# Names multiplied by way of PSUM, a head's search moved into the first turn, and earlier loads for the last stage of a decoder layer with PEER experts

## Chip, cores and metric

The kernel runs on one core of one Trainium2 chip. The metric is the device time of one execution in microseconds, taken as the median of several runs; one further execution was profiled. TensorE (PE, with its weight loads PEld), VectorE (DVE), ScalarE (ACT) and GpSimd (POOL) work from queues of their own; SyncE (SP) issues most transfers, ScalarE stores z and the gates, GpSimd gathers rows by index. They wait for one another through semaphores, all written by hand.

## What is computed

One decoder layer over 1024 tokens of width 1024, all in float32. Retention heads and sliding-window attention come first, with an output projection and a layer norm; they give h. Then comes the PEER feed-forward, which most of the time goes to:

```
q = (h @ w_pq).reshape(T, 8, 2, 128)                 # 8 heads, two halves
s = einsum('thpd,hpkd->thpk', q, sub_keys)           # 128 scores a half
s1, i1 = top_k(s[:, :, 0], 16); s2, i2 = top_k(s[:, :, 1], 16)
cand = s1[..., :, None] + s2[..., None, :]           # 256 sums
cand_idx = i1[..., :, None] * 128 + i2[..., None, :]
top_s, pos = top_k(cand, 16); idx = cand_idx at pos  # 16 experts a head
g = softmax(top_s)
a = gelu(h . u_tab[idx]) * g                         # 128 experts a token
y = sum over them of a * v_tab[idx]                  # tables of 16384 x 1024
out = layer_norm(2**0.25 * h + y)
```

## The kernel before

The 1024 tokens are 8 blocks of 128. The work goes in five stages: `project` (x by w_in), `attend`, `score` (queries and scores; beside it the search of heads 0 to 6 of blocks 0 and 1), `experts_in` and `experts_out`. Each product of float32 matrices is made of three in fp32r: a high part (ScalarE), a low part (the rest, subtracted by GpSimd or VectorE).

**`experts_in`.** TensorE multiplies all 128 tiles of u (128 experts each) with the tokens of blocks 3 to 7 and stores the products, z. For blocks 0, 1 and most of block 2 no such product is made: their 320 rows of u a token are gathered by index by GpSimd (`gather`, a ring of 6 tiles of 128 x 1024, 4 ahead) and multiplied by h on VectorE (`dot`, L1360). The stage is written out as 8 turns (s) of 32 slots (k); a slot is half a tile of z. `PER_TURN` says how many gathered rows each turn takes, `own_rows` spreads them over its slots; `DOT_BLOCKS` is the order of the blocks, 0, 2, 1. In an even slot ScalarE makes u_hi of the next tile (L857) and GpSimd then u_lo (L861); gathers stand behind u_lo in GpSimd's queue.

In the slots 0 to 27 of turns 0 to 5 VectorE searches block s + 2 (`top_piece`): for each of 8 heads one piece for each side (16 best of 128 scores, by MAX8, FIND_INDEX8 and MATCH_REPLACE8 in `top16`), one for the pairs (`pairs`: 80 candidate sums in four operations, L788, then `top16` on them), and for two heads together `decode` (L804 to L811: which row and column a best sum came from) and `names` (L818: a one-hot of 2 x 32 x 16 elements; L822: its product with the indices of the sides, top_i, in two operations of 512 elements; L824: the sum over it). In slot 28 `gates` divides the exponentials (ScalarE's `exp`, in slot 27) by their sum, and `keep_picked` writes the experts' numbers for the gathers. From turn 2 on a gate matrix of 128 x 128 for each token is made: VectorE's one-hots (`make_hot`, L1348, from iota in the PSUM tensor `near`), ScalarE's scaling (L1220), TensorE's product (L1188), ScalarE's evacuation into g_sb and a store to `gates`. Turns 6 and 7 have no search.

Head 7 of blocks 0 and 1, the only one that `score` leaves over, is searched ahead of turn 0: both blocks' sides and pairs, then decode, names, gates and keep_picked for block 0, then for block 1. ScalarE's two exps stand in slots 1 and 3. GpSimd issues the first four gathers in slot 4 when block 0 is kept; the first dot is in slot 6.

**`experts_out`.** For each of 32 rounds (r) of 4 tiles, z and gates are loaded (`load_z`, two buffers: the first is in `room` and is filled at the end of `experts_in`, the second is z_in1, g_in1), gelu and product give a, split in a_hi and a_lo (L1598, L1711), and TensorE adds a times v (L1568 to L1570) for the six blocks 2 to 7 into pairs of PSUM banks. v comes through two tiles v_raw (`load_v`) and is split (L1603, L1733). VectorE empties banks into y (L1726, L1728). Beside it the rows of v (and 64 of u) for blocks 0 and 1 are gathered in a ring of four (L1638) and added (L1694). For round 0, v's first two tiles are already loaded; SyncE's queue then reads: v's other two tiles of round 0, z and gates of round 1, h for blocks 3 to 6 (2 MB), h for blocks 0 and 1 (`rows_here`), v of round 1, the rest of h. VectorE's list for round 1 takes the blocks in the order of `made`: splitting v, emptying a bank, product, a_lo, and after the second block `start_block(0)` (L1685, L1686: y of block 0 scaled), for which it waits for rows_here.

## Time and profile before

| | us |
|---|---|
| three runs, median (lowest, highest) | 3035.75 (3030.55, 3037.25) |
| the profiled execution | 3034.71 |
| its span, first to last instruction | 3032.9 |
| busy in the span: PE, DVE, ACT, POOL | 2833.3, 2353.9, 1172.3, 1160.3 |
| granted TensorE clock, mean over the span | 0.973 of full |
| turn 0 of `experts_in` begins | 720.7 |
| TensorE's last product of `experts_in` ends | 1938 |

Times in the rows are microseconds from the span's start unless marked ns. A share of busy time over the whole span says little here, since the stages have different limits; the rows take the stages apart. Matmuls overlap, and their busy time counts overlap once. "Idle before" a row is the time that its engine stood still ahead of it, with what ended the wait.

### The profile page before, as it was taken

To read this page: it belongs to the slowest core of one execution; us is meant where nothing else is said; L and a number is where in the kernel's file an instruction comes from. 1 tells how busy PE (TensorE), PEld (TensorE's weight loads), DVE (VectorE), ACT (ScalarE), POOL (GpSimd) and SP (SyncE) were. 2 spreads that over 40 slices of the span, in tenths; PEclk is the share of its full clock that TensorE was granted. 3 is DMA by queue.
4 is the path that set the end of the run, shared out by engine and by line. 5 is a ranking of instruction groups with operands and counts; after the bars stand their busy time and mean duration, and the time that the engine had idled before them with its cause. 6 is when DMAs were issued, how large, how long until landed. Compare 5 with 4: busy or idle time off the path is not lost. (4 is left out here: it accounts for less than half of the span.)

```text
span 3032.9 us, 42916 instructions
## 1 busy us (share of the span) xinstructions
PE 2833.3 (93%) x15866; PEld 2540.8 (84%) x15866; DVE 2353.9 (78%) x4726; ACT 1172.3 (39%) x2223; POOL 1160.3 (38%) x878
## 2 busy tenths in 40 slices
PE   8997998999789999899999999879999999999998
PEld 7886886888789988888988999868888888888886
DVE  6125774567999998989898777378888888888887
ACT  3112332222122566656665768333233233333331
POOL 4113220002466544444444665233443444444441
PEclk9998999999899999999999999989999999999999
DMA  5214222223788777676777999789999999999991
GB/s 188 102 65 150 87 85 90 70 85 128 244 286 287 259 248 251 243 266 245 272 258 263 366 370 374 263 307 321 331 325 319 326 332 311 327 335 314 332 321 70
DMA packets 311484, 744.31 MB, mean 245 GB/s; under 512 B 22528, under 2 KB 136448, under 8 KB 308096
## 3 DMA queue, kind: packets, MB, share of 16 engines
q1 hardware_dynamic: 190976, 307.68, 30.8%
q0 software_dynamic: 92160, 335.59, 30.6%
q10 hardware_dynamic: 28160, 98.58, 8.1%
q8 instruction: 113, 1.85, 0.2%
q14 instruction: 75, 0.61, 0.1%
HBM read 623.26 MB, written 118.49 MB: 245 GB/s over the span
## 5 line engine op out<-in xcount | busy, mean ns | idle before, releaser
L1568 PE MATMUL y_ps<-v_hi,a_hi 128*128 128x512 f32 x1536 | 601.5, 392 | 27.5 <-DVE a_lo L1711 20.1
L1569 PE MATMUL y_ps<-v_lo,a_hi 128*128 128x512 f32 x1536 | 600.7, 391 | 0.0
L1570 PE MATMUL y_ps<-v_hi,a_lo 128*128 128x512 f32 x1536 | 600.7, 391 | 0.0
L861 POOL TENSOR_TENSOR u_lo<-u_raw,u_hi 128x1024 fp32r<-128x1024 f32 x128 | 307.8, 2404 | 618.5 <-ACT u_hi L857 618.1
L1178 PE MATMUL z_first<-hT_hi,u_hi 128*128 128x384 f32 x1024 | 360.5, 352 | 42.2 <-POOL u_lo L861 39.1
L1638 POOL DMA_INDIRECT v_rows<-in_v,room x176 | 235.8, 1340 | 343.1 <-DVE y L1694 325.2
L1568 PEld LDWEIGHTS y_ps<-v_hi,a_hi 128*128 128x128 f32 x1536 | 290.2, 189 | 89.0 <-DVE a_lo L1711 20.7
L1179 PE MATMUL z_first<-hT_lo,u_hi 128*128 128x384 f32 x1024 | 350.7, 342 | 0.0
L1180 PE MATMUL z_first<-hT_hi,u_lo 128*128 128x384 f32 x1024 | 350.0, 342 | 0.0
L1569 PEld LDWEIGHTS y_ps<-v_lo,a_hi 128*128 128x128 f32 x1536 | 290.2, 189 | 60.3
L1570 PEld LDWEIGHTS y_ps<-v_hi,a_lo 128*128 128x128 f32 x1536 | 290.0, 189 | 60.4
L1220 ACT ACTIVATE hot_g<-hot,gT 128x128 f32<-128x128 f32 x768 | 244.5, 391 | 213.4 <-DVE hot L1348 207.7
L1178 PE MATMUL z_rest<-hT_hi,u_hi 128*128 128x256 f32 x1024 | 297.1, 290 | 0.0
L1180 PE MATMUL z_rest<-hT_hi,u_lo 128*128 128x256 f32 x1024 | 289.6, 283 | 0.0
L1179 PE MATMUL z_rest<-hT_lo,u_hi 128*128 128x256 f32 x1024 | 289.6, 283 | 0.0
L1694 DVE SCALAR_TENSOR_TENSOR y<-v_rows,a_rows,y 128x1024 f32<-128x1024 f32 x176 | 225.7, 1282 | 63.2 <-DMA v_rows<-in_v,room 59.0
L1188 PE MATMUL g_ps<-hot_g,hot 128*128 128x128 f32 x1536 | 212.6, 284 | 64.2 <-ACT hot_g L1220 59.9
L1603 ACT ACTIVATE v_hi<-room 128x1024 fp32r<-128x1024 f32 x128 | 135.8, 1061 | 324.7 <-DMA room<-in_v 320.9
L1348 DVE TENSOR_TENSOR hot<-near,iT 128x1024 f32<-128x1024 f32 x192 | 233.7, 1221 | 33.9 <-PE g_ps L1188 33.5
L1188 PEld LDWEIGHTS g_ps<-hot_g,hot 128*128 128x128 f32 x1536 | 197.5, 197 | 73.3 <-ACT hot_g L1220 66.0
L1178 PEld LDWEIGHTS z_first<-hT_hi,u_hi 128*128 128x128 f32 x1024 | 200.0, 195 | 44.3 <-POOL u_lo L861 40.9
L1360 DVE CUSTOM_DVE_ANT_0 room<-room,h_ps 128x1024 f32<-128x1024 f32 x161 | 196.4, 1220 | 28.0 <-DMA room<-in_u,room 16.5
(213 smaller groups left out, 6033.0 us busy)
## 6 DMA issues: line engine op xcount, KB each, us to landing
u_raw<-in_uT SPq DMA_DIRECT2D x128, 512.0 KB, 4.5
room<-in_v SPq DMA_DIRECT2D x128, 512.0 KB, 7.1
gates<-g_sb ACTq DMA_DIRECT2D x24, 2048.0 KB, 9.8
z<-z_sb ACTq DMA_DIRECT2D x128, 320.0 KB
g_in<-gates SPq DMA_DIRECT2D x16, 1536.0 KB, 18.6
room<-gates SPq DMA_DIRECT2D x15, 1536.0 KB, 19.1
room<-z SPq DMA_DIRECT2D x16, 1280.0 KB, 7.7
z_in<-z SPq DMA_DIRECT2D x16, 1280.0 KB, 7.9
```

What stands on the lines that cost most here:

```text
L861: self.nc.gpsimd.tensor_tensor(self.u_lo[e][:], self.u_raw[e][:], self.u_hi[e][:].bitcast(F32), ALU.subtract).then_inc(self.u_lo_in[e], 1)
L1178: nc.tensor.matmul(o, u_hi[e][:, k], hT_hi[:, k, cols], start=(k == 0), stop=False)
L1179: nc.tensor.matmul(o, u_hi[e][:, k], hT_lo[:, k, cols], start=False, stop=False)
L1180: last = nc.tensor.matmul(o, u_lo[e][:, k], hT_hi[:, k, cols], start=False, stop=(k == KT - 1))
L1188: last = nc.tensor.matmul(g_ps[g][:, t], hot[g][:, 1, t], hot1_g[g][:, t], start=True, stop=True)
L1220: last = nc.scalar.activation(hot1_g[g][:, t], hot[g][:, 0, t], ACT.Copy, scale=gT[:, t0 + t:t0 + t + 1])
L1348: nc.vector.tensor_tensor(hot[g][:], bc(bc(iota_ps, 1, 4), 1, 2), bc(iT[:, :, t0:t0 + 4], 3, NK), ALU.is_equal).then_inc(hot_in[g], 1)
L1568: nc.tensor.matmul(o, ah, v_hi[p][:, i, c], start=(opens(r, s) and i == 0), stop=False)
L1569: nc.tensor.matmul(o, ah, v_lo[p][:, i, c], start=False, stop=False)
L1570: last = nc.tensor.matmul(o, al, v_hi[p][:, i, c], start=False, stop=(closes(r, s) and i == GROUP - 1))
L1638: nc.gpsimd.indirect_dma_start(out=rows_in[i % RING][:], out_offset=None, in_=d["u"] if table == "u" else d["v"].rearrange("a b c -> (a b) ...
L1694: nc.vector.scalar_tensor_tensor(y[:, b], rows_in[i % RING][:], a_rows[:, b, slot:slot + 1], y[:, b], ALU.mult, ALU.add).then_inc(row_used, 1)
```

## The change

It has three parts.

1. *By way of PSUM.* In `experts_in`, `pairs` first copies the 16 best scores of side 0 into `near`, behind iota, and the four sums read them there. `names` is split in `match` (L818 of before) and `weigh`; `weigh` copies the 64 indices into `near` and makes one product of 1024 elements instead of two of 512. In `score` nothing changes.
2. *The last head.* Only block 0's last head is searched ahead of turn 0. Block 1's goes into slots 28 to 31 of turn 0, its gates and keep_picked into slot 0 of turn 1, and ScalarE's exp for it into slot 31 of turn 0. The first dot moves from slot 6 to 8, the first four gathers are issued in slots 4 to 7 instead of all in slot 4. `PER_TURN` goes from 40, 40, 34, 34, 34, 34, 60, 44 to 34, 40, 34, 34, 34, 34, 62, 48.
3. *Round 1 loaded early.* One SBUF region, `late`, holds by turns what used to have tensors of their own: inputs of `project` and `attend`, then one-hots, their scaled copies, iT, gT, kept and one g_sb of `experts_in`, then z_in1, g_in1 and two tiles of 1024 of `experts_out`. SyncE loads these at the end of `experts_in`: gates and z of round 1, and v's tiles 2 and 3 of round 0. The two tiles serve in the gather ring afterwards (the third gather waits until they are split). `load_v(1)` moves ahead of the load of h for blocks 0 and 1; GpSimd no longer waits for z and gates of round 1 before its first gather.

The core of the diff (the moves into `late` of the first two stages are left out):

```diff
+def carve_late(room, *shapes):
+
+    ends = list(itertools.accumulate([int(np.prod(shape)) for shape in shapes], initial=0))
+    return [part(room.late[:, a:b], shape) for a, b, shape in zip(ends, ends[1:], shapes)]
...
+        self.late = sb("late", [P, 62 * P])
+        self.z_in1, self.g_in1, *self.late_rows = carve_late(
+            self, (GROUP, ZT), (DT // GT, GROUP * GT), (D,), (D,))
...
-    def pairs(self, link, b, h):
+    def pairs(self, link, b, h, near=None):
...
+        first_side = self.top[:, 0]
+        if near is not None:
+            first_side = near[:, NK:NK + TOPK]
+            link(nc.vector.tensor_copy(first_side, self.top[:, 0]))
         for first, n, wide in self.KEPT:
             part = self.cand[:, at:at + n * wide].rearrange("p (a c) -> p a c", c=wide)
-            last = nc.vector.tensor_tensor(part, bc(self.top[:, 0, first:first + n], 2, wide),
+            last = nc.vector.tensor_tensor(part, bc(first_side[:, first:first + n], 2, wide),
                                            bc(self.top[:, 1, 0:wide], 1, n), ALU.add)
...
+    def weigh(self, link, b, two, near=None):
...
+        if near is not None:
+            top_i = near[:, NK + TOPK:NK + 5 * TOPK].rearrange("p (a h c) -> p a h c", a=2, c=TOPK)
+            link(nc.vector.tensor_copy(top_i, self.top_i[:, b % 2, :, hs]))
+            pick = self.pick[:].rearrange("p a (h k) c -> p (a h) k c", k=TOPK)
+            link(nc.vector.tensor_tensor(pick, pick, bc(top_i.rearrange("p a h c -> p (a h) c"), 2, TOPK), ALU.mult))
...
-    PER_TURN = [40, 40, 34, 34, 34, 34, 60, 44]
+    PER_TURN = [34, 40, 34, 34, 34, 34, 62, 48]
...
-            first, end = 6 if s == 0 else 0, 3 * SLOTS // 4 if s == TB - 1 else SLOTS
+            first, end = 8 if s == 0 else 0, 3 * SLOTS // 4 if s == TB - 1 else SLOTS
...
+                        for e in range(2):
+                            sp.wait_ge(z_stored[e], 16 * 4)
+                        sp.dma_start(ahead.g_in1[:], gates[:, :, GROUP * GT:2 * GROUP * GT]).then_inc(ahead.z1_here, 16)
+                        sp.dma_start(ahead.z_in1[:], d["z"].rearrange("n e t -> e n t")[:, GROUP:2 * GROUP]
+                                     ).then_inc(ahead.z1_here, 16)
+                        for e in range(2):
+                            sp.dma_start(ahead.late_rows[e], d["v"][2 + e]).then_inc(ahead.late_v_here[e], 16)
...
-                        if s == 0 and k in (1, 3):
-                            act.wait_ge(gaps, k // 2 + 1)
-                            tk.exp(k // 2).then_inc(exps, 1)
+                        if s == 0 and k == 1:
+                            act.wait_ge(gaps, 1)
+                            tk.exp(0).then_inc(exps, 1)
...
+                        if s == 0 and k == SLOTS - 1:
+                            act.wait_ge(gaps, 3)
+                            tk.exp(1).then_inc(exps, 1)
...
-                            for i in range(EARLY):
-                                gather(i)
+                        if s == 0 and 4 <= k < 4 + EARLY:
+                            gather(k - 4)
...
+                def last_head(b, n):
+                    if n < 2:
+                        tk.side(link, n, b, PH - 1, tk.s_cp[:, b, n])
+                    elif n == 2:
+                        tk.pairs(link, b, PH - 1, near)
+                        tk.gaps(b).then_inc(gaps, 1)
+                        tk.decode(link, b, Q - 1)
+                    else:
+                        tk.match(link)
+                        tk.weigh(link, b, Q - 1, near)
...
+                            if s == 0 and k >= TOPK_SLOTS:
+                                last_head(1, k - TOPK_SLOTS)
+                            if s == 1 and k == 0:
+                                v.wait_ge(exps, 3)
+                                tk.gates(link, 1)
+                                keep_picked(1)
...
-        rows_in = ahead.rows + [sb(f"v_rows{i}", [P, D]) for i in range(RING - len(ahead.rows))]
+        rows_in = ahead.rows + [sb("v_rows", [P, D])] + ahead.late_rows
...
-                load_v(0, first=2)
-                load_z(1)
                 load_h(slice(GB + 1, TB - 1), cycled_here)
+                load_v(1)
                 load_h(slice(0, GB), rows_here)
-                load_v(1)
                 load_h(slice(GB, GB + 1), held_here)
...
-                        pool.wait_ge(z_here[1], 32)
                         for k in range(EARLY):
+                            if k == 2:
+                                pool.wait_ge(v_lo_in[0], 2)
+                                pool.wait_ge(v_lo_in[1], 2)
                             gather(k)
```

Three pieces of the engines' order show it. First VectorE in `experts_in`, ahead of turn 0, from block 0's decode on: `ab` holds rows and columns, `room` the one-hot and its product, `found` the names. Before:

```order
L811 TENSOR_TENSOR ab<-ab,past 128x32
L818 TENSOR_TENSOR room<-ab,places 128x1024
L822 TENSOR_TENSOR room<-room,top_i 128x512 x2
L824 TENSOR_REDUCE found<-room 128x2x32
L833 TENSOR_REDUCE gap_sum<-gap_e 128x8
```

Now:

```order
L824 TENSOR_TENSOR ab<-ab,past 128x32
L830 TENSOR_TENSOR room<-ab,places 128x1024
L839 CAST near<-top_i 128x64
L841 TENSOR_TENSOR room<-room,near 128x1024
L847 TENSOR_REDUCE found<-room 128x2x32
L856 TENSOR_REDUCE gap_sum<-gap_e 128x8
```

The two products have become a cast into PSUM and one product that reads it.

Second, VectorE at the same place a little later, where block 0 is kept (the ISA row counts it as picked). Before:

```order
L1318 COPY room<-found 128x128
L1321 SCALAR_TENSOR_TENSOR room<-found 128x128
L1323 ISA
L804 TENSOR_SCALAR step<-pos 128x32
L805 TENSOR_SCALAR step<-step 128x32
```

Now:

```order
L1350 COPY room<-found 128x128
L1353 SCALAR_TENSOR_TENSOR room<-found 128x128
L1355 ISA
L781 MAX top<-s_in0 128x8
L782 MAX_INDEX top_i<-top,s_in0 128x8
```

Block 1's decode no longer follows; the first piece of block 2's search (s_in) does.

Third, SyncE's queue from the last loads of `experts_in` (v_raw is in `room`; UNCONDITIONAL_BRANCH is the border of the stages). Before:

```order
L1157 DMA room<-in_v 128x1024 x2
L1160 DMA room<-gates 128x4x128
L1117 UNCONDITIONAL_BRANCH
L1523 UNCONDITIONAL_BRANCH
L1534 DMA room<-in_v 128x1024 x2
L1527 DMA z_in1<-z 128x4x640
L1528 DMA g_in1<-gates 128x24x128
L1537 DMA y<-h 128x4x1024
L1537 DMA y<-h 128x2x1024
L1534 DMA room<-in_v 128x1024 x4
```

Now:

```order
L1179 DMA room<-in_v 128x1024 x2
L1182 DMA room<-gates 128x4x128
L1186 DMA late<-gates 128x24x128
L1187 DMA late<-z 128x4x640
L1190 DMA late<-in_v 128x1024 x2
L1139 UNCONDITIONAL_BRANCH
L1570 UNCONDITIONAL_BRANCH
L1584 DMA y<-h 128x4x1024
L1581 DMA room<-in_v 128x1024 x4
L1584 DMA y<-h 128x2x1024
```

z, gates and two tiles of v have moved ahead of the border, and v of round 1 ahead of the second load of h.

## Rows read from the trace of the kernel before

**Rows 1.** stretch, length, busy PE, PEld, DVE, ACT, POOL, PEclk, DMA, GB/s:
```profile
720.70:998.50 277.80, 238.66 (x1537) 236.73 (x1537) 260.08 (x804) 63.64 (x101) 153.95 (x113) 0.93 0.79 263
998.50:1646.50 648.00, 588.33 (x4108) 581.72 (x4109) 600.62 (x1518) 393.22 (x834) 287.63 (x203) 0.96 0.72 254
1646.50:1791.10 144.60, 142.68 (x1030) 141.67 (x1029) 109.33 (x155) 100.42 (x211) 93.11 (x75) 1.00 0.96 360
1791.10:1938.00 146.90, 144.25 (x1030) 142.29 (x1028) 95.82 (x131) 100.08 (x214) 75.72 (x57) 1.00 0.89 339
```
**Rows 2.** waits in turn 0, 720 to 875 us:
```profile
POOL room L1289 <- DVE room L1360: 35.9, 9, 17.3
PE z_first L1178 <- POOL u_lo L861: 32.7, 6, 15.6
```
**Rows 3.** timeline of PE, a long gap and a short one in brackets:
```profile
998.46 0.44 PE L1178 MATMUL z_first<-hT_hi,u_hi 128*128 128x384 f32 x1 [2.96 <-POOL u_lo L861]
...
1235.98 0.58 PE L1188 MATMUL g_ps<-hot_g,hot 128*128 128x128 f32 x1 [5.38 <-ACT hot_g L1220]
```
**Rows 4.** busy time by stretch around these two gaps; PEclk is the granted clock:
```profile
995.50:1003.00 7.50, 4.54 (x28) 4.51 (x28) 6.74 (x15) 1.50 (x3) 6.69 (x6) 1.00 0.91 303
1232.70:1239.30 6.60, 3.32 (x13) 3.32 (x14) 6.42 (x15) 2.42 (x6) 1.24 (x2) 0.50 0.71 246
```
**Rows 5.** timeline of DVE and of POOL, a held product of L822:
```profile
1227.46 3.50 DVE L822 TENSOR_TENSOR room<-room,top_i 128x512 f32<-128x512 f32 x2
...
1227.93 2.49 POOL L861 TENSOR_TENSOR u_lo<-u_raw,u_hi 128x1024 fp32r<-128x1024 f32 x1 [5.14 <-ACT u_hi L857]
```
**Rows 6.** busy time of L822 alone by stretch: stretch, length, DVE busy (x):
```profile
720.70:998.50 277.80, 12.95 (x20) 0.93 0.79 263
998.50:1646.50 648.00, 38.36 (x32) 0.96 0.72 254
```
**Rows 7.** timeline of DVE, operations that nothing holds:
```profile
741.95 0.18 DVE L805 TENSOR_SCALAR step<-step 128x32 uint32<-128x32 uint32 x1
742.17 0.18 DVE L806 TENSOR_SCALAR past<-step 128x32 uint32<-128x32 uint32 x1
...
754.53 0.45 DVE L788 TENSOR_TENSOR room<-top 128x32 f32<-128x32 f32 x4
...
908.76 1.22 DVE L1360 CUSTOM_DVE_ANT_0 room<-room,h_ps 128x1024 f32<-128x1024 f32 x1
910.14 1.22 DVE L1360 CUSTOM_DVE_ANT_0 room<-room,h_ps 128x1024 f32<-128x1024 f32 x1
```
**Rows 8.** busy time of L788 alone by stretch:
```profile
720.70:998.50 277.80, 14.03 (x72) 0.93 0.79 263
998.50:1646.50 648.00, 34.02 (x128) 0.96 0.72 254
```
**Rows 9.** groups by line, DVE: count, busy us, mean ns of one, idle before:
```profile
L1348 DVE TENSOR_TENSOR hot<-near,iT 128x1024 f32<-128x1024 f32 x192 | 233.7, 1221 | 33.9 <-PE g_ps L1188 33.5
...
L1733 DVE TENSOR_TENSOR v_lo<-room,v_hi 128x1024 fp32r<-128x1024 f32 x128 | 155.9, 1218 | 36.9 <-ACT v_hi L1603 36.9
...
L704 DVE TENSOR_SCALAR room<-pa,room,gn_rstd 128x128 f32<-128x128 f32 x32 | 10.9, 400 | 2.6 <-POOL gn_rstd L626 2.6
```
**Rows 10.** timeline, where the last stage begins: PE's gaps and VectorE's scaling of y:
```profile
1976.07 0.76 PE L1568 MATMUL y_ps<-v_hi,a_hi 128*128 128x512 f32 x1 [7.44 <-DVE y L1726]
...
1979.10 0.69 DVE L1686 TENSOR_SCALAR y<-y 128x1024 f32<-128x1024 f32 x1
...
2008.52 0.79 PE L1568 MATMUL y_ps<-v_hi,a_hi 128*128 128x512 f32 x1 [13.96 <-DVE a_lo L1711]
```
**Rows 11.** busy time by stretch, the last stage in its stride:
```profile
2100.00:2150.00 50.00, 50.00 (x222) 41.45 (x221) 40.32 (x55) 16.32 (x24) 18.75 (x16) 1.00 0.91 318
```
**Rows 12.** DMA issues: KB each, median us from issue to landing:
```profile
room<-in_v SPq DMA_DIRECT2D x128, 512.0 KB, 7.1
```
**Rows 13.** busy time of L804 alone by stretch:
```profile
998.50:1646.50 648.00, 13.92 (x16) 0.96 0.72 254
```

More of the change, by code:

```diff
@@ L315, in __init__ @@
         self.v_here = [sem(f"v_here{e}") for e in range(2)]
+        self.late_v_here = [sem(f"late_v_here{e}") for e in range(2)]
+        self.z1_here = sem("z1_here")
         self.gelu_in, self.prod_in = sem("gelu_in"), sem("prod_in")
@@ L322, in carve @@
         self.taken += n
[L323 to L324 removed]
+        return part(piece, shape)
 def attend(nc, d, hT_hi, hT_lo, room, spent):
@@ L1056, in experts_in @@
         s_in = [sb(f"s_in{j}", [P, 2, NK]) for j in range(4)]
-        iT, gT = sb("iT", [P, 2, P]), sb("gT", [P, P])
-        hot = [sb(f"hot{g}", [P, 2, 4, NK]) for g in range(2)]
-        hot1_g = [sb(f"hot1_g{g}", [P, 4, NK]) for g in range(2)]
-        g_sb = [sb(f"g_sb{b}", [P, NK, GT]) for b in range(2)]
+        iT, gT, kept, *rest = carve_late(
+            ahead, (2, P), (P,), (3, PH * TOPK), *[(2, 4, NK)] * 2, *[(4, NK)] * 2, (NK, GT))
+        hot, hot1_g, g_sb = rest[0:2], rest[2:4], [rest[4], sb("g_sb", [P, NK, GT])]
         rows_in = ahead.rows + ahead.v_raw
@@ L1340, in top_piece @@
                         tk.decode(link, b, q)
+                        tk.match(link)
                     elif n == 7:
-                        tk.names(link, b, q)
+                        tk.weigh(link, b, q, near)
                 def make_hot(step):
@@ L1370, in first_product @@
                     nc.vector.tensor_tensor(zs, zs, gs, ALU.mult).then_inc(ahead.prod_in, 1)
-                for b in range(2):
-                    for p in range(2):
-                        tk.side(link, p, b, PH - 1, tk.s_cp[:, b, p])
-                    tk.pairs(link, b, PH - 1)
-                    tk.gaps(b).then_inc(gaps, 1)
-                for b in range(2):
-                    tk.decode(link, b, Q - 1)
-                    tk.names(link, b, Q - 1)
-                    v.wait_ge(exps, b + 1)
-                    tk.gates(link, b)
-                    keep_picked(b)
+                def last_head(b, n):
[5 more added lines that the diff above has]
+                        tk.decode(link, b, Q - 1)
+                    else:
+                        tk.match(link)
+                        tk.weigh(link, b, Q - 1, near)
+                for n in range(4):
+                    last_head(0, n)
+                v.wait_ge(exps, 1)
+                tk.gates(link, 0)
+                keep_picked(0)
                 for s in range(TB):
@@ L1439, in experts_out @@
         y_ps = [bank(f"y_ps{n}") for n in range(8)]
-        z_here = [sem(f"z_here{p}") for p in range(2)]
+        z_here = [sem("z0_here"), ahead.z1_here]
         v_here = ahead.v_here
@@ L1484, in closes, with raw @@
             return r == NG - 1 or (s not in HELD and run(r, s) < LAST * (r + 1))
+        def raw(r, i):
+            return ahead.late_rows[i - 2] if r == 0 and i >= 2 else v_raw[i % 2]
         def made(r):
@@ L1529, in load_z, with load_v @@
                         z_here[p], 16)
-                def load_v(r, first=0):
-                    for i in range(first, GROUP):
-                        wait(sp, v_lo_in[i % 2], 2 * r + i // 2)
+                def load_v(r):
+                    for i in range(GROUP):
+                        wait(sp, v_lo_in[i % 2], 1 if r == 1 and i < 2 else 2 * r + i // 2)
                         sp.dma_start(v_raw[i % 2][:], d["v"][GROUP * r + i]).then_inc(v_here[i % 2], 16)
@@ L1601, in split_v @@
                 def split_v(r, i):
-                    act.wait_ge(v_here[i % 2], 16 * (2 * r + i // 2 + 1))
-                    nc.scalar.activation(v_hi[r % 2][:, i], v_raw[i % 2][:], ACT.Copy).then_inc(v_hi_in[i % 2], 1)
+                    if r == 0 and i >= 2:
+                        act.wait_ge(ahead.late_v_here[i % 2], 16)
+                    else:
+                        act.wait_ge(v_here[i % 2], 16 * (2 * r + i // 2 if r else 1))
+                    nc.scalar.activation(v_hi[r % 2][:, i], raw(r, i)[:], ACT.Copy).then_inc(v_hi_in[i % 2], 1)
                 split_v(0, 0)
```

58 lines of the change are left out of this document (25 added, 33 removed).

## The prediction

> **What bounds the kernel now.** I read the page first, then the busy time by stretch, then the waits and the timeline at the places that the change touches. The span is 3032.9 us; the profiled execution took 3034.71 us, 1.0 us under the median of the three runs, 3035.75 us. The sum below is made against 3034.7 us; the median lies within 1 us of that.
>
> The expert stage runs from 720.7 to 1938 us in 8 turns. In turns 0 and 1 and in turns 2 to 5 VectorE is busy 260 of 278 us and 601 of 648 us, and most of the rest passes between instructions that wait for one another: it is a full engine. In turns 6 and 7 it is busy 109 of 145 us, and TensorE is busy 143 of 145 us and 144 of 147 us [rows 1]. So **turns 0 to 5 go at VectorE's pace, turns 6 and 7 at TensorE's**. In turn 0 the coupling is roundabout: GpSimd waits for dot products before it may gather on (35.9 us), and TensorE waits for the u_lo behind those gathers (32.7 us) [rows 2]. TensorE's gaps in the gate turns are long twice a turn (5.38 us at 1230 us); its granted clock stands at 0.50 of full, the 1.2 GHz level, from 1232.7 to 1239.3 us, while after a gap of 2.96 us, in a stretch from 995.5 to 1003.0 us, it stays at 1.00 [rows 3, 4].
>
> Part of VectorE's time is no work. The two products of L822 at 1227.46 us take 3.50 us; GpSimd's u_lo began at 1227.93 us, before the second product, and took 2.49 us [rows 5]. In turns 0 and 1 the 20 products of L822 take 12.95 us, 1.29 us a pair; in turns 2 to 5 the 32 take 38.36 us, 2.40 us a pair [rows 6]. The four small sums of L788 take 0.45 us together when nothing holds them [rows 7], and 34.02 us for 32 groups in turns 2 to 5, 14.03 us for 18 groups in turns 0 and 1 [rows 8].
>
> **The sum, part by part.**
>
> *Sums and products by way of PSUM, turns 2 to 5.* Both kinds now have one operand in PSUM. The make_hot of L1348 (PSUM and SBUF) runs on VectorE 192 times at a mean of 1221 ns beside the same GpSimd work, and is never stretched [rows 9]. So I let all stretching of these two kinds go: L788 34.02 - 32 x 0.45 = 19.6 us, L822 38.36 - 16 x 1.29 = 17.7 us, together 37.3 us. Added are 32 copies of 16 elements and 16 casts of 64. No such copy is in the trace; a linked 32-element operation goes by at 0.22 us start to start [rows 7], and per element L1348 costs 1.2 ns, so 0.21 and 0.26 us: 10.9 us. The copies could cost half (pipelined) or twice. One product of 1024 replaces a pair of 512: 1.22 against 1.29 us, nothing. Net **-26.4 us**. All of it counts: VectorE waits for TensorE before L1348, 33.5 us in all [rows 9], but in turns 2 to 5 only in the slots behind the search.
>
> *TensorE's clock.* The gate turns have eight long gaps of TensorE, two each, all in slots where VectorE is held. The 26.4 us spread over them are 3.3 us each, so 5.4 us become 2.1 us, shorter than the gap of 2.96 us that cost no clock [rows 3, 4]. Of a spell at half rate, 3.3 us lie behind the end of the gap at 1235.98 us, which costs TensorE 1.7 us: 13 us in eight spells. Only the later one of each turn falls where the turn goes at TensorE's pace, 7 us, of which I take **-6 us** (bounds 0 and -13).
>
> *Turns 0 and 1.* PER_TURN drops six dot products from turn 0; one takes 1.38 us of VectorE [rows 7]: -8.3 us. Stretched L788: 14.03 - 18 x 0.45 = 5.9 us go; L822 gives nothing. Added: 18 copies and 10 casts, 6.4 us. Block 1's last head moves behind block 0's first use: the same instructions on the same engine, so it is only later. It lets the first dot come some 12 us earlier, which fills VectorE no better. In turn 0 ScalarE's exp for block 1 now stands at slot 31 and waits for VectorE's slot 30; behind it queue u_hi, then u_lo, then gathers. Four gathered rows lie ahead of VectorE there, about 6 us of it, so I cost it at nothing; without this cover it is 3 to 5 us, once. Net **-8 us** (bounds -3 and -13).
>
> *Turns 6 and 7* take the six dot products back. VectorE has room (109 of 145 us), but the DMA engines are at 0.96 and 0.89 of their time and move 360 GB/s in turn 6 [rows 1]. Six rows-by-index are 6 x 0.52 MB; if every byte lengthened the turn, 8.7 us. TensorE is the bound, and it shows no wait for loads, so I take **+1.5 us** (bounds 0 and +9).
>
> *The loads of the last stage's second round.* Now z, gates and two rows of v (3.8 MB) are issued behind the last gates of turn 7, before TensorE ends there, when the last gathers are done. Before, they were issued first in the last stage, ahead of everything. TensorE stood still twice for it: 7.44 us to 1976.07 us, since VectorE had to have v of round 1 before it could empty a PSUM bank, and 13.96 us to 2008.52 us for the last a_lo of round 1 [rows 10]. The first gap should shrink to some 2 us. The second is the one that counts: a_lo comes at the end of VectorE's list of round 1, 29.4 us after it scaled y (1979.10 us), and that list is paced by ten gathered rows in a ring of four. What now sets the list's start? The load of h for blocks 0 and 1 (rows_here) is issued behind all four v of round 1. TensorE finishes block 1 of round 0 72 products after 1944.1 us, at 0.225 us each [rows 11], about 1963 us with the slow clock there; VectorE's add, product, v_lo and a_lo bring 1967 us; then v and 1 MB of h land in 7.1 us [rows 12]: 1974 us against 1979. Five us earlier, and one more because z and gates of round 2 no longer meet the gathers: **-6 us** (bounds 0 and -14). TensorE's wait at the start of the stage stays, as does the slow clock behind the second gap.
>
> Sum: -26.4 - 6 - 8 + 1.5 - 6 = -44.9 us. **3034.7 - 44.9 = 2989.8 us profiled, 2990 us as a median.**
>
> A rule against this change: the Trainium skill (VectorE: DVE Perf Modes, section "The TRN2 errata") gives VectorE a fixed 120 cycles when it reads PSUM and 58 when it reads SBUF. By it each of the 226 added PSUM reads would cost some 65 ns more, an estimate of 15 us in all, and the time would be about 3005 us; rival C is this rule taken as a mechanism. The trace does not bear it out at 1024 elements: L1348 reads PSUM in 1221 ns and L1733 only SBUF in 1218 ns [rows 9].
>
> **The rivals.**
>
> *A: the stretching moves on.* Decode (L804 to L811) and match still read SBUF alone, and decode is held too: the 16 operations of L804 in turns 2 to 5 take 13.92 us, where an unheld one takes 0.18 us like L805, so 11.0 us are holding [rows 7, 13]. If GpSimd's u_lo now met each of the 16, at 2.4 us, that would be 38.4 us, 27.4 more: all of the 26.4 us are gone, and with the gaps the clock's 6 us. Time: 3034.7 + 1 - 8 + 1.5 - 6 = 3023 us. For it: u_lo runs once in two slots, whatever VectorE does. Against: the holds repeat from turn to turn at the same slots, and I move VectorE by less than a slot.
>
> *B: the last two turns pay for the rows.* The DMA engines set the pace there, and six rows cost 8.7 us: 2997 us. For it the 0.96; against it TensorE's 143 of 145 us.
>
> *C, slower: short reads from PSUM are dear.* Place: the four sums of each pairing, 50 groups in the stage. They overlap now and take 0.45 us. The short kind that reads PSUM slowly in the trace is L704, 128 elements at 400 ns [rows 9]. If each sum took 400 ns and they didn't overlap, a group would take 1.60 us: +1.15 x 50 = 57.5 us on the full engine, and the time would be 3047 us. It decides from 0.9 us more a group (45/50). In a mild form, 0.1 us more for each of the 226 reads of sums and products, it costs 23 us: 3013 us. Against both: L704 also reads two scalars a partition, and L1348 is not slow.
>
> *D: the loads give nothing.* The earlier loads meet the last stores of z, or the wait for h takes the place of the wait for v, and a_lo comes at 2008 us as before: 2996 us. It is also the case in which the third part does not do what it says.
>
> **How the numbers follow.** Forecast as summed 0.57, A 0.17, B 0.08, C 0.07 (0.03 in full, 0.04 mild), D 0.11. The forecast's own bounds go from -17 us (copies at twice the price, no clock, the near bounds elsewhere) to some -70 us; the range 2965 to 3023 us takes these in, with B, D and the mild C, and ends at A; outside stay the full C and the far half of A. About 0.2%, 6 us, is what a measurement of this kernel can tell from no change. Faster 0.91 (all but the full C and a poor A), same 0.05, slower 0.04.
>
> **What would show it.** In the new profile: L801 and L841 (the new lines) never above 0.6 us a group and 1.3 us; the copies at 0.2 us; turns 2 to 5 at 153 to 156 us instead of 161 to 163, the clock column near 1.00 in them; turns 0 and 1 together near 270 us; turns 6 and 7 within 2 us of before; TensorE's second gap of the last stage still over 10 us but ending near 2003 us less what came before. I am wrong if L817, the new decode line, is held in all four groups of a turn (A), if turn 6 is over 148 us (B), if L801 goes over 1.3 us a group (C), or if the last stage takes as long as before (D).

## The result and the profile after

The changed kernel takes **2990.47 us** (median of four runs, 2987.77 to 2992.45) against 3036.5 us for the kernel before on the same chip: ratio 0.9858, 95% interval 0.9846 to 0.987. The forecast was 2990 us. The total is right to half a microsecond, which its terms don't deserve: all of them are off, one by 8 us. The parts tell more.

The profiled execution has a span of 2987.1 us against 3032.9 us, 45.8 us less. Busy time by stretch (stretch, length, busy PE, PEld, DVE, ACT, POOL, granted clock, DMA share, GB/s), the turns 0, 1, 2 to 5, 6 and 7, answers to [rows 1]:

```profile
718.60:851.10 132.50, 117.76 (x768) 116.75 (x768) 123.51 (x413) 31.17 (x50) 71.58 (x51) 0.95 0.78 262
851.10:984.00 132.90, 119.83 (x768) 118.61 (x768) 124.12 (x397) 32.44 (x51) 76.86 (x56) 0.95 0.80 266
984.00:1601.30 617.30, 583.67 (x4109) 576.65 (x4109) 571.73 (x1550) 392.45 (x834) 286.19 (x203) 0.98 0.74 266
1601.30:1748.90 147.60, 142.98 (x1030) 141.77 (x1029) 111.45 (x159) 100.49 (x211) 95.09 (x77) 1.00 0.96 362
1748.90:1902.40 153.50, 146.57 (x1029) 143.70 (x1028) 103.31 (x139) 100.47 (x213) 79.09 (x61) 0.99 0.96 364
```

Turns 0 and 1 fall by 12.4 us, turns 2 to 5 by 30.7 us; turns 6 and 7 **grow by 9.7 us**. TensorE's products of the last stage run from 1908.6 to 2972.1 us, 10.3 us less than before; the stages ahead of turn 0 end 2.1 us earlier. For turn 0 with the first product of turn 1 (718.6 to 852 us; [rows 2] is the same stretch before) TensorE's waits for u_lo come to 14.8 us, not 32.7 us. The longest, 8.3 us, stands right ahead of turn 1, where before it was 5.8 us (waited for: us in total, times, longest):

```profile
POOL room L1321 <- DVE room L1393: 22.6, 8, 6.3
...
PE z_first L1207 <- POOL u_lo L884: 14.8, 5, 8.3
```

VectorE in turns 2 to 5, by line (busy us, mean ns of one, idle before). These lines answer to [rows 6, 8, 13]:

```profile
L841 DVE TENSOR_TENSOR room<-room,near 128x1024 f32<-128x1024 f32 x16 | 19.5, 1220 | 0.6
...
L801 DVE TENSOR_TENSOR room<-near,top 128x16 f32<-128x16 f32 (+1 forms) x128 | 13.9, 172 | 1.1
...
L822 DVE TENSOR_TENSOR ab<-ab,step 128x32 uint32<-128x32 uint32 x16 | 9.5, 591 | 0.5
...
L817 DVE TENSOR_SCALAR step<-pos 128x32 uint32<-128x32 uint32 x16 | 6.3, 394 | 0.0
...
L798 DVE COPY near<-top 128x16 f32<-128x16 f32 x32 | 5.4, 168 | 0.0
...
L820 DVE TENSOR_SCALAR step<-step 128x32 uint32<-128x32 uint32 x16 | 5.0, 312 | 0.0
...
L839 DVE CAST near<-top_i 128x64 f32<-128x64 uint32 x16 | 3.6, 228 | 0.5
```

Sums and products took 72.4 us there and take 33.5 us, plus 9.0 us for copies and casts: **29.9 us less**, and VectorE's busy time of the stretch fell by 28.9 us. In decode instructions are still held: behind the means stand three of 2.3 us among others of 0.19 us (L822), one of 2.4 us (L820), and three of 1.35 to 1.37 us among others of 0.17 us (L817).

The last stage's start answers to [rows 10]. TensorE's first gap is gone; the second (in brackets: idle before, and what ended it) comes 54.8 us after its start, not 64.4 us. VectorE scales y (L1736) 27.9 us after TensorE's start (before: 35.0 us), behind a wait for h:

```profile
1936.19 0.29 DVE L1735 TENSOR_TENSOR a_rows<-a_rows,room 128x128 f32<-128x128 f32 x1 [5.80 <-DMA y<-h]
1936.52 0.69 DVE L1736 TENSOR_SCALAR y<-y 128x1024 f32<-128x1024 f32 x1
...
1963.44 0.79 PE L1613 MATMUL y_ps<-v_hi,a_hi 128*128 128x512 f32 x1 [14.20 <-DVE a_lo L1761]
```

### The profile page after: what moved, and what is told of

Read it like the earlier page. It is cut to its first block and busy times, and to the rows that moved or that the text cites. A ratio compares the mean times of both kernels' runs of the same rounds, so it can differ in the third digit from the quotient of the medians.

```text
span 2987.1 us, 42970 instructions
## 1 busy us (share of the span) xinstructions
PE 2828.1 (95%) x15866; PEld 2533.9 (85%) x15866; DVE 2319.3 (78%) x4776; ACT 1170.7 (39%) x2223; POOL 1155.5 (39%) x878
## 5 line engine op out<-in xcount | busy, mean ns | idle before, releaser
L1249 ACT ACTIVATE late<-late 128x128 f32<-128x128 f32 x768 | 244.5, 391 | 183.9 <-DVE late L1381 163.8
L1686 POOL DMA_INDIRECT late<-in_v,room x128 | 160.9, 1257 | 247.9 <-DVE y L1744 227.6
L1381 DVE TENSOR_TENSOR late<-near,late 128x1024 f32<-128x1024 f32 x192 | 233.8, 1221 | 26.7 <-PE g_ps L1217 25.1
L1217 PE MATMUL g_ps<-late 128*128 128x128 f32 x1536 | 208.4, 280 | 45.1 <-ACT late L1249 35.2
L1217 PEld LDWEIGHTS g_ps<-late 128*128 128x128 f32 x1536 | 192.9, 193 | 55.8 <-ACT late L1249 41.6
L1393 DVE CUSTOM_DVE_ANT_0 u_rows<-u_rows,h_ps 128x1024 f32<-128x1024 f32 x159 | 193.9, 1220 | 32.4 <-DMA u_rows<-in_u,room 20.3
```

Source lines behind the costliest of these rows:

```text
L1217: last = nc.tensor.matmul(g_ps[g][:, t], hot[g][:, 1, t], hot1_g[g][:, t], start=True, stop=True)
L1249: last = nc.scalar.activation(hot1_g[g][:, t], hot[g][:, 0, t], ACT.Copy, scale=gT[:, t0 + t:t0 + t + 1])
L1381: nc.vector.tensor_tensor(hot[g][:], bc(bc(iota_ps, 1, 4), 1, 2), bc(iT[:, :, t0:t0 + 4], 3, NK), ALU.is_equal).then_inc(hot_in[g], 1)
L1393: nc.vector.tensor_tensor_reduce(rows_in[r][:], rows_in[r][:], h_ps[:], 1.0, 0.0, ALU.mult, ALU.add, ahead.z_rows[:, b, slot:slot + 1]).th ...
L1686: nc.gpsimd.indirect_dma_start(out=rows_in[i % RING][:], out_offset=None, in_=d["u"] if table == "u" else d["v"].rearrange("a b c -> (a b) ...
```

## The experiments

Twelve kernels; each ratio is to runs of the kernel before on the same chip, whose median was 3036.5 us beside the changed kernel and 3033.7, 3034.5 and 3032.7 us beside the groups below. The split of each by its own trace, from the first product of a turn to that of the next (the last column: from TensorE's first product of the last stage to the start of its last), us:

| kernel | median | ratio to before (95%) | turns 0, 1 | 2 to 5 | 6, 7 | last stage |
|---|---|---|---|---|---|---|
| before | 3036.5 | | 277.8 | 648.0 | 291.4 | 1073.4 |
| changed | 2990.5 | 0.9858 (0.9846 to 0.987) | 265.4 | 617.3 | 301.1 | 1063.1 |
| no PSUM form | 3027.8 | 0.9979 (0.9969 to 0.9988) | 269.6 | 649.4 | 303.3 | 1062.4 |
| PSUM form alone | 2997.0 | 0.9874 (0.9857 to 0.989) | 277.1 | 615.9 | 291.9 | 1072.1 |
| late loads | 2995.5 | 0.987 (0.9853 to 0.9886) | 265.3 | 617.1 | 307.6 | 1067.1 |
| old split of rows | 2990.6 | 0.9857 (0.984 to 0.9873) | 274.6 | 618.4 | 291.6 | 1062.7 |
| sums only | 3009.5 | 0.9923 (0.9907 to 0.994) | 270.3 | 628.2 | 303.1 | 1062.0 |
| decode in PSUM too | 2968.2 | 0.9781 (0.9765 to 0.9797) | 254.3 | 607.2 | 305.1 | 1063.0 |
| h sooner | 2989.0 | 0.985 (0.9834 to 0.9867) | 265.6 | 617.1 | 305.2 | 1058.7 |
| decode in PSUM, h sooner | 2966.5 | 0.978 (0.9764 to 0.9796) | 254.3 | 604.3 | 303.6 | 1060.1 |
| the same, 8 rows moved | 2960.2 | 0.9756 (0.974 to 0.9773) | 254.3 | 614.9 | 293.6 | 1059.4 |
| the same, old split | 2962.3 | 0.9763 (0.9747 to 0.9779) | 262.1 | 606.2 | 290.9 | 1059.7 |
| the same, more in the middle | 2982.0 | 0.9828 (0.9812 to 0.9844) | 262.1 | 630.0 | 286.9 | 1061.3 |
| short dots | 2985.8 | 0.9843 (0.9827 to 0.986) | 265.8 | 614.1 | 294.4 | 1063.2 |

**1. The PSUM form: undone, and alone.** Undone in the changed kernel:

```diff
-                            tk.pairs(link, b, h, near)
+                            tk.pairs(link, b, h)
...
-                        tk.weigh(link, b, q, near)
+                        tk.weigh(link, b, q)
```

> The changed kernel, with the candidate sums and the products by names back in their old form (both operands in SBUF), everything else as changed. Theory (the shared port is the main term of the gain): the sums and products are again held for GpSimd's descriptor work, so turns 2 to 5 grow from 617.3 us by about 26 to 31 us, turns 0 and 1 by 0 to 5 us (there the old sums were held as well), and the total goes to about 3020 us (3014 to 3026), ratio to before 0.995. Rival (the gain of turns 2 to 5 comes from the new order of the rows or of the last head, not from PSUM): turns 2 to 5 stay within 5 us of 617 and the total within 2990 to 2998 us. In the windows: held instructions of L822 in turns 2 to 5 about 10 to 20 with 1 to 3 us each under the theory, none under the rival.

Alone is the kernel before with the new `pairs`, `match` and `weigh`, and nothing else of the change.

> The kernel before with nothing but the PSUM form of the sums and products (match and weigh run one behind the other, as names did). Theory: turns 2 to 5 go from 648.0 us to about 617 to 622 us, turns 0 and 1 gain 2 to 6 us since sums stand there too, turns 6 and 7 and the last stage stay, total 3000 to 3008 us. Rival A (the holds move to the decode that stands ahead of them): turns 2 to 5 stay at 640 to 650 us and the total at 3030 to 3036 us; then the gain of the changed kernel would hang on match standing in another slot than the products. If this run and the one without PSUM add up to the whole change (about -31 and about -15 us), the parts are independent.

Without it 3027.8 us, 1.8 us beyond the upper end of the theory's interval (3014 to 3026); alone 2997.0 us, 3 us better than its lower end. The two add up: 0.2% and 1.3% against 1.4% for the whole. **The PSUM form is about 37 of 43 to 46 us.** Turns 2 to 5 are 32.1 us longer without it, 1 us more than the theory's 26 to 31 us. How a hold looks, in the kernel without it (start, us, engine, line; VectorE's sums, then GpSimd's u_lo beside them):

```profile
1001.20 2.39 POOL L884 TENSOR_TENSOR u_lo<-u_raw,u_hi 128x1024 fp32r<-128x1024 f32 x1 [4.00 <-ACT u_hi L880]
...
1001.50 2.44 DVE L801 TENSOR_TENSOR room<-top 128x32 f32<-128x32 f32 x4
...
1058.18 3.50 DVE L845 TENSOR_TENSOR room<-room,top_i 128x512 f32<-128x512 f32 x2
...
1058.63 2.51 POOL L884 TENSOR_TENSOR u_lo<-u_raw,u_hi 128x1024 fp32r<-128x1024 f32 x1 [5.11 <-ACT u_hi L880]
```

The first of four sums begins 0.3 us after u_lo and is done only when u_lo is: u_lo ends at 1003.59 us, the four sums at 1003.94 us, where unheld they would have ended at 1001.95 us [rows 7]. The second product is held likewise, while the first, which began 0.45 us ahead of u_lo, runs through. In that kernel 38 of 200 sums of turns 0 to 5 overlap a u_lo, with a mean of 832 ns; in the changed kernel 67 do, with a mean of 172 ns, and the others have 171 ns. The overlap has not gone, the hold has. What holds is u_lo, GpSimd's subtraction: each of the long sums and products overlaps one and ends with it, so the "descriptor work" of the first expectation names the wrong work. The Trainium skill (SBUF — State Buffer, section "SBUF: two separate sides") calls the pair of ports that VectorE and GpSimd share an exclusive lock, taken by an operation of VectorE with two SBUF inputs; these lines agree.

**2. One of the two forms.**

```diff
-                        tk.weigh(link, b, q, near)
+                        tk.weigh(link, b, q)
```

> The changed kernel with only the candidate sums by PSUM; the products by names have their old SBUF form again. The run without PSUM for either took 3027.8 us, the changed kernel 2990.5 us: 37 us for both. Theory (each form's part is its own holds, as summed in the windows of the kernel before in turns 2 to 5: 11 held sums 17.9 us, 7 held products 15.4 us): the products alone bring back some 10 to 15 us in turns 2 to 5 and 2 to 6 us in turns 0 and 1, total 3003 to 3012 us. Rival (a hold freed at one place moves to the next two-operand instruction behind it, so one form alone gives nearly nothing or nearly all): total above 3018 us, with the held products' time in turns 2 to 5 above 22 us, or below 2997 us.

3009.5 us, inside the theory's interval: the parts add, 19 us for the products and 18 us for the sums. Busy time of the products in turns 2 to 5, and of the sums:

```profile
988.30:1616.50 628.20, 33.86 (x32) 0.97 0.73 261
...
988.30:1616.50 628.20, 13.92 (x128) 0.97 0.73 261
```

**3. Decode in PSUM as well.** step, past, the places of match and the reciprocal of gates move into free columns of `near`:

```diff
+        self_step, self_past = self.step, self.past
+        if near is not None:
+            self_step, self_past = (near[:, c:c + 32].bitcast(U32).rearrange("p (h k) -> p h k", h=2) for c in (208, 240))
...
-        link(nc.vector.tensor_scalar(self.step, pos, 4, None, ALU.logical_shift_right))
+        link(nc.vector.tensor_scalar(self_step, pos, 4, None, ALU.logical_shift_right))
```

> The changed kernel with decode's two scratch tiles, match's places and the gates' reciprocal also in the PSUM tile near, so that no two-operand or scalar instruction of VectorE between the dots has all its operands in SBUF. Theory (the port explains every hold that is left: L817, L820, L822 in turns 2 to 5, some 12 us, and about 12 us in turns 0 and 1): no VectorE instruction of L815 to L835 over 0.6 us but match itself, turns 2 to 5 605 to 610 us, turns 0 and 1 253 to 262 us, total 2966 to 2980 us. Rival (PSUM operands are dearer or the held time goes to the conversions and to the gathers' own slots): VectorE's lines of decode each 20 to 60 ns longer and the total within 2985 to 2993 us.

2968.2 us, 22 us under the changed kernel, as the theory said. Busy time by stretch (turns 0 and 1, 2 to 5, 6 and 7), then lines of turns 2 to 5:

```profile
718.90:973.20 254.30, 235.67 (x1537) 233.57 (x1537) 236.11 (x811) 62.73 (x100) 148.01 (x107) 0.96 0.82 276
973.20:1580.40 607.20, 581.66 (x4107) 576.15 (x4108) 560.08 (x1550) 395.44 (x835) 285.31 (x203) 0.98 0.76 270
1580.40:1885.50 305.10, 292.17 (x2057) 289.00 (x2055) 212.97 (x297) 201.00 (x423) 175.01 (x137) 0.98 0.95 358
```
```profile
L821 DVE TENSOR_SCALAR near<-near 128x32 uint32<-128x32 uint32 x16 | 3.2, 199 | 0.6
...
L826 DVE TENSOR_TENSOR near<-ab,near 128x32 uint32<-128x32 uint32 x16 | 3.1, 196 | 0.6
...
L820 DVE TENSOR_SCALAR near<-pos 128x32 uint32<-128x32 uint32 x16 | 2.9, 183 | 0.0
```

The eight lines of decode take 24.5 us in turns 2 to 5, where in the changed kernel they take 35.9 us: 11.4 us less, and the stretch is 10.1 us shorter. Eleven of the 26 runs of L826 overlap a u_lo and take 196 ns like the others. An operation of decode that reads and writes PSUM costs 199 ns, against 183 ns in SBUF.

**4. The loads.** The early loads undone, z, gates and v at the last stage's start again, into their new place:

```diff
-                        sp.dma_start(ahead.g_in1[:], gates[:, :, GROUP * GT:2 * GROUP * GT]).then_inc(ahead.z1_here, 16)
...
+                for e in range(2):
+                    sp.dma_start(ahead.late_rows[e], d["v"][2 + e]).then_inc(ahead.late_v_here[e], 16)
+                load_z(1)
                 load_h(slice(GB + 1, TB - 1), cycled_here)
-                load_v(1)
                 load_h(slice(0, GB), rows_here)
+                load_v(1)
```

> The changed kernel, with the early loads of the last stage's second round (z, the gates' rows and the two v rows into the one-hots' place) moved back to the start of the last stage, ahead of h. Theory (the early loads are what took 10.3 us from the last stage): the PE gap of some 7 us near the stage's start is back, the stage is 1070 to 1074 us again, total 2996 to 3002 us. Rival D (the loads gave nothing and the last stage is shorter for another reason, its clock): stage within 3 us of 1063, total 2988 to 2993 us. It also splits turns 6 and 7, which grew by 9.7 us: if the early loads' bytes delay the gathered rows there, turn 7 falls from 153.5 us towards 147 us; if the four to six rows more in these turns are the cause, both turns stay as they are (147.6 and 153.5 us).

2995.5 us, half a microsecond under the theory's interval. The stage takes 4.0 us more, not 7 to 11. The first gap is back at half its old size (TensorE's gaps):

```profile
1943.56 0.47 PE L1609 MATMUL y_ps<-v_hi,a_hi 128*128 128x512 f32 x1 [3.58 <-DVE y L1773]
...
1974.62 0.80 PE L1609 MATMUL y_ps<-v_hi,a_hi 128*128 128x512 f32 x1 [12.86 <-DVE a_lo L1758]
```

So of the 10.3 us some 4 are the early issue, with the order of v and h that the run put back along with it, and 6 belong to what this kernel keeps. That is above all two tiles of v in a place of their own, no longer in line for v_raw; it was not tried alone. Turns 6 and 7 are no shorter without the early loads (307.6 us), so these loads are not what lengthened them.

Then one transfer moved:

```diff
                 load_h(slice(GB + 1, TB - 1), cycled_here)
-                load_v(1)
+                load_v(1, range(2))
                 load_h(slice(0, GB), rows_here)
+                load_v(1, range(2, GROUP))
```

> The changed kernel with one transfer moved in SyncE's list: h for the row blocks goes out ahead of the third and fourth v rows of round 1, where the queues stood still (0 GB/s at 1924 to 1930 us). Theory (the 14.2 us gap of TensorE is what the scaling of y and the list behind it make it): the 5.8 us wait of VectorE for h goes, y is scaled about 22 us after TensorE's start instead of 27.9 us, the gap is 8 to 10 us, total 2983 to 2987 us. Rival (the gap hangs on the work of the list, not on its start, since VectorE then waits for GELU or for the v rows instead): gap 13 to 15 us, total 2989 to 2992 us.

The mechanism is the theory's, the sum is not: 2989.0 us lies outside its 2983 to 2987 us, with an interval that overlaps the changed kernel's. In the trace VectorE's wait for h is gone, y is scaled 21.8 us after TensorE's start, and the gap is 9.79 us:

```profile
1933.80 0.69 DVE L1737 TENSOR_SCALAR y<-y 128x1024 f32<-128x1024 f32 x1
...
1962.05 0.79 PE L1614 MATMUL y_ps<-v_hi,a_hi 128*128 128x512 f32 x1 [9.79 <-DVE a_lo L1762]
```

The stage is 4.4 us shorter, while turns 6 and 7 of this execution took 4.1 us longer. Turn 6 alone, which this run leaves as it was, took 153.4 us here, 153.9 us with late loads and 147.6 us in the changed kernel: so far do profiled executions differ there.

**5. Turns 6 and 7: rows, transfers or VectorE.** First the old split of the rows:

```diff
-    PER_TURN = [34, 40, 34, 34, 34, 34, 62, 48]
+    PER_TURN = [40, 40, 34, 34, 34, 34, 60, 44]
```

> The changed kernel, with the gathered rows shared out over the turns as before (40 40 34 34 34 34 60 44, not 34 40 34 34 34 34 62 48). Rival B in its own form (VectorE and the gathers are full in all these turns, and a row costs the same wherever it stands): turn 0 grows by 6 rows at 1.38 us each, 8.3 us, turns 6 and 7 fall by the same 8.3 to 10 us, total within 3 us of 2990 us. Theory that turns 6 and 7 are bounded by DMA (share 0.96 there) and turn 0 by VectorE: turns 6 and 7 fall by 4 to 9 us and turn 0 grows by 8 to 13 us, since the six rows there meet the held instructions too, total 2990 to 2996 us. If turns 6 and 7 stay at 301 us, the rows are not what made them longer.

2990.6 us against 2990.5: **moving the six rows was worth nothing**. Turns 0 and 1 grow by 9.2 us, turns 6 and 7 fall by 9.5 us. Over all runs, turns 6 and 7 took 301.1 to 307.6 us in the seven kernels with 62 and 48 rows there and full dots, and 290.9 to 291.9 us in the four with 60 and 44: six rows cost 9 to 17 us, and the changed kernel's profile shows nearly the least. Both expectations name a sum near 2990 us, and the parts fit either.

To tell them apart, three quarters of each dot of those turns were left out, the gathers not:

```diff
+                    w = slice(0, 256 if i >= 210 else D)
-                    nc.vector.tensor_tensor_reduce(rows_in[r][:], rows_in[r][:], h_ps[:], 1.0, 0.0, ALU.mult, ALU.add,
+                    nc.vector.tensor_tensor_reduce(rows_in[r][:, w], rows_in[r][:, w], h_ps[:, w], 1.0, 0.0, ALU.mult, ALU.add,
```

> The changed kernel with the dots of the 110 rows of turns 6 and 7 over the first 256 of 1024 elements: it leaves out three quarters of those dots, and gathers the same bytes. Each such dot takes about 0.3 to 0.5 us instead of 1.22 us, so VectorE's busy time in the two turns falls from 214.8 to 115 to 135 us. Theory (the transfers set the pace of these turns): they stay at 296 to 306 us, the total within 2984 to 2994 us. Rival (VectorE, by the chain dot, row used, gather, dot, sets it): they fall by 8 us or more, total below 2984 us.

```profile
1598.20:1892.60 294.40, 287.54 (x2057) 284.24 (x2055) 128.28 (x297) 200.50 (x424) 174.45 (x137) 1.00 0.98 371
```

VectorE's busy time fell by 86.5 us (214.8 to 128.3) and the turns by 6.7 us, with the DMA engines at 0.98 and 371 GB/s. The total, 2985.8 us, lies in the theory's interval, but its interval overlaps the changed kernel's. The turns lie between the two forecasts, 1.6 us below the theory's 296 us and 1.3 us above the rival's 293.1 us. The profiled execution was the fastest of the four (2979.3 us; the others took 2985.1 to 2986.7 us). So this run doesn't settle it for either side: with short dots the transfers fill the turns, and six rows still cost 3.0 us; the other 6.7 of the 9.7 us went with the length of the dots. With full dots, gathered rows, dots and one-hots wait for one another in VectorE's queue. The longest gap of TensorE in the changed kernel's turn 6 shows it: a dot waits for its gathered row, the one-hots (L1381) stand behind it, ScalarE behind them, TensorE behind ScalarE:

```profile
1729.70 1.22 DVE L1393 CUSTOM_DVE_ANT_0 u_rows<-u_rows,h_ps 128x1024 f32<-128x1024 f32 x1 [2.35 <-DMA u_rows<-in_u,room]
...
1732.10 1.28 ACT L1249 ACTIVATE late<-late 128x128 f32<-128x128 f32 x4 [5.90 <-DVE late L1381]
...
1733.43 0.38 PE L1217 MATMUL g_ps<-late 128*128 128x128 f32 x1 [2.90 <-ACT late L1249]
```

VectorE's waits for gathered rows in both turns come to 37.9 us, before 34.7 us:

```profile
DVE u_rows L1393 <- DMA u_rows<-in_u,room: 20.3, 16, 4.2
...
DVE room L1393 <- DMA room<-in_u,room: 17.6, 14, 4.5
```

**6. Put together.** Decode in PSUM with h sooner, and on it three splits of the rows:

> Both of the two runs before in one kernel: decode, places and reciprocal in PSUM, and h sooner. Theory: the two lie in different stages and add up: 2960 to 2976 us (about -14 to -24 us for the first, -4 to -6 us for the second, from 2990.5 us). Rival: the gathers become the bound once VectorE is quicker (DMA share is 0.96 in turns 6 and 7 already), and the total stays above 2980 us.

```diff
-    PER_TURN = [34, 40, 34, 34, 34, 34, 62, 48]
+    PER_TURN = [34, 40, 36, 36, 36, 36, 58, 44]
```

> The kernel with decode in PSUM and h sooner (2966.5 us), with eight gathered rows taken from turns 6 and 7 into turns 2 to 5 (34 40 36 36 36 36 58 44, not 34 40 34 34 34 34 62 48). Theory (turns 6 and 7 are bounded by the transfers of the gathered rows, where a row costs 1.6 to 2.4 us: 9.5 to 16 us for six in the runs so far; turns 2 to 5 by VectorE, 1.31 us for a dot and its read): turns 6 and 7 fall by 12 to 16 us, turns 2 to 5 grow by 10 to 11 us, total 2960 to 2966 us. Rival (a row costs the same everywhere, as the run with the old split said, 2990.6 against 2990.5 us): total 2965 to 2969 us.

The next has 40, 40, 34, 34, 34, 34, 60, 44:

> The kernel with decode in PSUM and h sooner, with the rows shared out as before the change (40 40 34 34 34 34 60 44). With no held instruction left in turns 0 and 1, six rows there should cost 6 x 1.4 us, 8.4 us, and give back 10 to 14 us in turns 6 and 7. Theory (turns 6 and 7 bounded by transfers): 2960 to 2965 us. Rival (same price everywhere): 2965 to 2969 us.

And the last:

```diff
-    PER_TURN = [34, 40, 34, 34, 34, 34, 62, 48]
+    PER_TURN = [40, 40, 38, 38, 38, 38, 50, 38]
```

> The same with 40 40 38 38 38 38 50 38: 22 rows fewer in turns 6 and 7 than in the changed kernel. Theory: turns 6 and 7 stop being bounded by transfers and come down to TensorE's own pace, 142 to 144 us each (their busy time of TensorE), so only some 15 to 18 us of 305 are to be had there, while the first six turns take 22 rows at 1.3 to 1.4 us, 30 us: total 2975 to 2985 us. Rival (VectorE has slack in turns 2 to 5 once nothing is held): below 2962 us.

Together 2966.5 us, as added up. Eight rows moved to the middle gave 2960.2 us, the old split 2962.3 us; both are in the theory's interval, but the three intervals overlap, and in the profiled executions what turns 6 and 7 gain (10.0 us, not the 12 to 16 us forecast) the middle loses (10.6 us). The split is close to flat here. Twenty-two rows is too many, 2982.0 us: turns 6 and 7 reach TensorE's pace, 286.9 us for 285.7 us of products (first the middle, then turns 6 and 7):

```profile
980.70:1610.70 630.00, 589.92 (x4109) 582.05 (x4109) 579.81 (x1582) 393.32 (x835) 299.73 (x219) 0.97 0.76 274
1610.70:1897.60 286.90, 285.72 (x2056) 283.84 (x2055) 188.81 (x253) 201.63 (x423) 153.43 (x115) 1.00 0.92 340
```

The lowest median, 2960.2 us, is 1.0% under the changed kernel's and 2.4% under the one before.

## Why the prediction was right, and where it wasn't

- **Sums and products, -26.4 us: right, and a little small.** By VectorE's rows it is -29.9 us. Of the 3.5 us, 1.9 are the copies and casts (9.0 us, not 10.9), 1.1 the products (one of 1024 takes 1.22 us, a pair of 512 took 1.29 us, times 16; the sum had set this at nothing), 0.5 the sums (13.9 us, not 14.4). The run with this part alone shows the cause.
- **TensorE's clock, -6 us: this reasoning failed.** The gaps shrank as forecast: eight were 5.4 to 5.6 us long, now none inside these turns is over 2.43 us. But "shorter than the gap of 2.96 us that cost no clock" is no rule. Here a gap of 2.43 us ends at 1588.90 us, and the granted clock is at half, the 1.2 GHz level:

```profile
1588.90 2.08 PE L1217 MATMUL g_ps<-late 128*128 128x128 f32 x8 [2.43 <-ACT late L1249]
```
```profile
1588.80:1592.20 3.40, 3.30 (x13) 3.30 (x14) 3.40 (x6) 2.55 (x8) 0.00 (x0) 0.50 0.86 333
```

  Six such stretches of 3.4 us stand in turns 2 to 5, five behind gaps of 2.19 to 2.43 us and one behind the gap of 3.57 us ahead of turn 2, while a gap of 2.39 us (to 1282.14 us) and the one of 2.90 us in turn 6 cost no clock. Before, it was at half for some 48 us of these turns, now for 20 us, and for the same 4108 products TensorE's busy time fell by 4.7 us. But beyond VectorE's 29.9 us the turns gained only 0.8 us. The clock alone was not tried; by this difference it gave the turns about -1 us, and the whole of turns 2 to 5 came right (-30.7 for -32.4) because one term was too small and the other too large.
- **Turns 0 and 1, -8 us: right in kind, -12.4 us.** The six dots are worth 9.2 us (forecast 8.3). With them back, turns 0 and 1 are 2.5 us shorter than with the PSUM form alone; that difference is most likely the new place of block 1's last head, which was costed at nothing; it was not tried alone. The PSUM form gave 0.7 us alone and 4.2 us beside the rest: the holds fall elsewhere once the order changes. ScalarE's late exp cost nothing that shows: it ran at 854.10 us, behind TensorE's wait of 8.3 us at the turn's border, and the u_lo of that wait stood behind gathers that waited 6.3 and 3.6 us for dots.
- **Turns 6 and 7, +1.5 us: mis-sized; it is +9.7 us.** The step was "TensorE is the bound, and it shows no wait for loads". That was true of before and not of after, where TensorE's waits for ScalarE in these turns (scaled one-hots, L1249, and the emptying of g_ps, L1260) come to 9.7 us, before 4.2 us. The transfers had no room from the start. The 0.89 of turn 7 [rows 1] is a mean of 0.97 in the 24 slots that gather and 0.56 in the last eight (first two lines: before; last two: after):

```profile
1791.10:1909.60 118.50, 115.92 (x838) 114.16 (x837) 91.93 (x125) 90.76 (x197) 68.21 (x54) 1.00 0.97 371
1909.60:1937.90 28.30, 28.30 (x194) 28.12 (x192) 3.89 (x7) 9.29 (x16) 7.52 (x3) 1.00 0.56 204
...
1748.90:1874.10 125.20, 118.28 (x837) 115.61 (x837) 97.15 (x133) 91.19 (x197) 71.89 (x58) 0.99 0.96 369
1874.10:1902.40 28.30, 28.29 (x194) 28.09 (x192) 6.16 (x7) 9.29 (x16) 7.20 (x3) 1.00 0.99 343
```

  The whole growth of turn 7, 6.7 us, lies in the 24 slots. The early loads lift the last eight slots to 0.99 and cost them nothing. Rival B, with 0.08, had the size, 8.7 us. Its mechanism, transfers alone, holds in part: with short dots 6.7 of the 9.7 us went, though the same bytes moved. Its sign, turn 6 over 148 us, did not show (147.6 us), though in other kernels with the same rows turn 6 took up to 153.9 us. And it was no rival to the forecast: it happened inside it, and it is the whole gain of the six dots in turn 0. How the rest divides between transfers and the wait chain stays open.
- **The last stage, -6 us: right mechanism, -10.3 us.** The first gap went whole, and the list began 27.9 us after TensorE's start, not 35.0 us, for the reason worked out (which gave 30 us); it also ran 26.9 us instead of 29.4 us. The forecast gave the tiles of v in a place of their own no price. D is refuted.
- **A:** decode went on being held, but not more. Its eight lines in turns 2 to 5 take 35.9 us, before 34.8 us. L804 [rows 13] was held 8 times of 16; now it is L817, held 3 times of 16, and L822 is held 3 times and L820 once. "All four groups" of a turn did not occur.
- **C:** a sum that reads PSUM takes 172 ns, the same sum in SBUF 175 ns in `score` of the same kernel. The rule of the Trainium skill (VectorE: DVE Perf Modes, section "The TRN2 errata") would have made it 65 ns dearer, an estimate; it does not show for these operations.

The chances leaned the right way. The hit to 0.5 us is luck: errors of +8 and +2 us (turns 6 and 7, turns 2 to 5) and of -4, -4 and -2 us (turns 0 and 1, the last stage, the stages ahead of turn 0) cancelled.

## What to carry to other kernels

Where VectorE and GpSimd work side by side, look in the trace for VectorE's small operations whose mean is far above their median, and see whether they end when GpSimd's instruction does. One operand in PSUM frees them; the copy that puts it there costs 0.17 us for 16 numbers and 0.23 us for 64. Go on until no sum, product or operation with a constant is left that has all its operands in SBUF: what this change left gave another 22 us. And ask of work that is moved what is full where it lands, slot by slot and not by a turn's mean: six rows moved from a stretch full of VectorE to one full of DMA were worth nothing.
